# adaLN blocks as TensorE's stationary operand in the first stage of a decoder layer

## The diff under test

For the seven blocks, `ada_column` loads each 128 x 128 piece of the block as stationary operand and multiplies it with one column of `c_act`, eight times for each of two column sets, and the sums stand in PSUM as columns at once. The row, its copy on ScalarE and the turn are gone. The order of TensorE's work is adapted. On VectorE two weight subtractions (`group_low(1, 0)` and `group_low(0, 2)`) move behind the second set of columns.

```diff
-            def ada_row_sum(q):
+            def ada_column(q):
                 pe.wait_ge(s_ada[q], 16)
                 pe.wait_ge(s_cact, 1)
-                row = ada_row_ps[ADA_BY_PE.index(q)]
-                for k in range(8):
-                    ins = mm(row, c_act[:, k:k + 1], ada_start[q][:, k, :], start=(k == 0), stop=(k == 7))
-                ins.then_inc(s_ada_row, 1)
-
-            def ada_turn(q):
-
-                i = ADA_BY_PE.index(q)
-                pe.wait_ge(s_ada_rowed, i + 1)
                 for m in range(2):
-                    at = i * ADA_W + m * P
-                    ins = mm(ada_cols(ADA_ORDER[q], m), ada_row[:, at:at + P], ones[0:1, 0:1], start=True, stop=True)
+                    for k in range(8):
+                        ins = mm(ada_cols(ADA_ORDER[q], m), ada_start[q][:, k, m * P:(m + 1) * P], c_act[:, k:k + 1],
+                                 start=(k == 0), stop=(k == 7))
                 ins.then_inc(s_ada_mm, 1)
...
             for d in range(8):
                 square_sum(0, d)
-            ada_row_sum(0)
+            ada_column(0)
             for d in range(8):
                 square_sum(1, d)
-            ada_row_sum(1)
-            ada_row_sum(2)
-            ada_turn(0)
-            ada_turn(1)
-            ada_row_sum(3)
-            ada_turn(2)
-            ada_turn(3)
-            ada_row_sum(5)
+            for q in (1, 2, 3, 5):
+                ada_column(q)
             pair_step(0, 0)
-            ada_row_sum(6)
-            ada_turn(5)
-            ada_row_sum(7)
-            ada_turn(6)
+            ada_column(6)
+            ada_column(7)
             ada_sum(ADA_ORDER[4])
-            ada_turn(7)
...
-            def ada_row_copy(q):
-                i = ADA_BY_PE.index(q)
-                act.wait_ge(s_ada_row, i + 1)
-                fn(ada_row[:, i * ADA_W:(i + 1) * ADA_W], ada_row_ps[i], ACT.Copy).then_inc(s_ada_rowed, 1)
...
-            for q in range(4):
-                ada_row_copy(q)
             group_hi(0, 0)
             set_hi(0)
-            ada_row_copy(5)
             ada_scale(4)
             scale_t1()
             group_hi(0, 1)
             set_hi(4)
             snapshot(0, 0)
-            ada_row_copy(6)
             group_hi(1, 0)
             group_hi(0, 2)
-            ada_row_copy(7)
             modulate_x22()
...
             modulated(x_b12, 0)
             ada_tree(4)
             group_low(0, 1)
-            group_low(1, 0)
-            group_low(0, 2)
             first_columns(1)
             modulated(x_b21, 1)
+            group_low(1, 0)
             set_low(1)
...
             set_low(2)
             gate_sum(0)
+            group_low(0, 2)
             dve.wait_ge(*made("x12", 4))
             difference(t3, x_b22, x_b12)
```

More of the change, by code:

```diff
@@ L56 @@
 ADA_BY_PE, ADA_BY_DVE = (0, 1, 2, 3, 5, 6, 7), (4,)
-ADA_ROWS = len(ADA_BY_PE)
 ADA_ORDER = (4, 5, 0, 1, 6, 7, 2, 3)
@@ L118, in reduced @@
 def reduced(e):
-    return ADA_BY_DVE.index(ADA_ORDER.index(e)) + 1 if e < ADA_FIRST else e + 1 - ADA_ROWS
+    return ADA_BY_DVE.index(ADA_ORDER.index(e)) + 1 if e < ADA_FIRST else e + 1 - len(ADA_BY_PE)
 def conv_tile(g, j):
@@ L364, in kernel_program @@
         ada_start = [sb(f"ada_start{j}", kb, [8, ADA_W]) for j, kb in enumerate((88, 96, 104, 112, 120, 128, 136, 168))]
-        ada_row = sb("ada_row", 66, [ADA_ROWS * ADA_W])[0:1]
         SLOTS_R, SLOTS_L = (120, 128, 136, 148, 156, 164, 176, 184), tuple(range(24, 88, 8))
@@ L493, in kernel_program @@
         psU = ctx.enter_context(nc.psum_tensor("psU", [P, T], F32))
-        ada_row_ps = [psG[0:1, a, b, 0:ADA_W] for a, b in ((0, 0), (0, 1), (1, 0), (1, 1), (1, 0), (1, 1), (1, 0))]
         def sem(name):
@@ L521, in kernel_program @@
         s_xback = [sem(f"x_again{j}") for j in range(2)]
-        s_ada_row, s_ada_rowed, s_ada_a, s_ada_red, s_ada_mm, s_ada_done, s_cols, s_g1 = (sem(n) for n in (
-            "ada_row_summed", "ada_row_copied", "ada_scaled_act", "ada_reduced", "ada_summed", "mod_written", "scale_columns", "gate1_column"))
+        s_ada_a, s_ada_red, s_ada_mm, s_ada_done, s_cols, s_g1 = (sem(n) for n in (
+            "ada_scaled_act", "ada_reduced", "ada_summed", "mod_written", "scale_columns", "gate1_column"))
         s_sq, s_acc, s_ms, s_rt, s_rstd, s_xr, s_hhi = (sem(n) for n in (
```

## The computation

```python
c_act = jax.nn.silu(c)                                   # (1, 1024)
mod = (c_act @ w_ada[l] + b_ada[l]).reshape(b, 9, 1024)  # w_ada: 1024 x 9216
sh1, sc1, g1, sh2, sc2, g2, sh3, sc3, g3 = [mod[:, i] for i in range(9)]
h = rmsnorm(x, norm1_w[l]) * (1 + sc1) + sh1
x = x + 0.5 * g1 * swiglu(h, ffn1_w_gu[l], ffn1_w_down[l])   # SwiGLU_1, d_ff 2816
...                                                          # mixer, SwiGLU_2, final norm
```

## The kernel as it stood

| | |
|---|---|
| median of 3 runs | 1560.7 us (1556.26 to 1561.09) |
| profiled execution | 1559.33 us |
| its span on the slowest core (core 3) | 1557.5 us (other cores 1538.9 to 1552.7) |
| mean granted TensorE clock, core 3 | 0.982 |
| TensorE matmul busy | 1498.8 us, 96% of the span |
| VectorE, ScalarE, GpSimd busy | 56%, 39%, 28% |
| chain of waits, 0 to 112 us: `ada_row_sum` (L918), `ada_start` transfer, `set_lo` (L1748) | 19.0%, 16.6%, 10.5% |

### One profiled run, no edit

The page is one execution under the profiler, slowest core; times in us unless marked ns, Lnnn a source line. Parts: engine busy times, 40 slices in busy tenths (PEclk is TensorE's granted clock), DMA queues, the critical chain, the costliest instruction groups (busy, mean ns, idle before and its releaser), DMA issues.

```text
span 1557.5 us, 17517 instructions; the slowest of 8 cores (1538.9 to 1557.5 us)
## 1 busy us (share of the span) xinstructions
PE 1498.8 (96%) x6884; PEld 1210.7 (78%) x6884; DVE 872.0 (56%) x1072; ACT 614.7 (39%) x760; POOL 439.5 (28%) x236
## 2 busy tenths in 40 slices
PE   6889999999999999999899999999999999998997
PEld 2568888888888788888678888888888888865876
DVE  3855555555322655337843433567566666576875
ACT  3643333333333312124543232345543444355764
POOL 0047677777775112134424332000000000000000
PEclk9999999999999999999999999999999999999877
DMA  9236656565223932223221111233323321177990
GB/s 297 92 94 196 183 184 190 185 187 176 82 81 106 305 103 97 76 61 92 67 96 41 54 41 55 76 103 128 101 95 95 118 99 68 68 261 279 315 319 14
DMA packets 54465, 205.53 MB, mean 132 GB/s; under 512 B 6128, under 2 KB 7280, under 8 KB 47088
## 3 DMA queue, kind: packets, MB, share of 16 engines
q1 hardware_dynamic: 54384, 204.42, 41.4%
HBM read 191.81 MB, written 12.58 MB: 131 GB/s over the span
## 4 chain that ended last, share of the span: by engine, by line
PE 82%; DVE 8%; ACT 3%; DMA 3%; issue 2%; POOL 1%; SPq 0%; DVEq 0%; ACTq 0%; POOLq 0%
PE psG L819 12%; PE psG L821 12%; PE psG L820 12%; PE psG L897 8%; PE psG L898 8%; PE psG L899 8%; PE psS L805 3%; PE psG L1215 2%; PE psG L1217 2%; PE psG L1216 2%; PE psU L1109 2%; PE psU L1034 2%; PE psG L918 1%; PE psU L1072 1%; PE psU L1054 1%
## 5 line engine op out<-in xcount | busy, mean ns | idle before, releaser
L897 PE MATMUL psG<-set_hi,w_l 128*128 128x512 f32 x616 | 244.3, 397 | 11.3 <-DVE set_lo L1748 5.3
L819 PE MATMUL psG<-h_hi,w_lo 128*128 128x512 f32 x592 | 243.6, 412 | 4.4 <-POOL w_lo L2352 1.7
L898 PE MATMUL psG<-set_lo,w_h 128*128 128x512 f32 x616 | 240.9, 391 | 0.0
L899 PE MATMUL psG<-set_hi,w_h 128*128 128x512 f32 x616 | 240.8, 391 | 0.0
L821 PE MATMUL psG<-h_hi,w_hi 128*128 128x512 f32 x592 | 231.3, 391 | 0.0
L820 PE MATMUL psG<-h_lo,w_hi 128*128 128x512 f32 x592 | 230.8, 390 | 0.0
L2375 POOL TENSOR_TENSOR w_l<-w_x,w_h 128x1024 fp32r<-128x1024 f32 (+1 forms) x82 | 176.5, 2155 | 108.7 <-ACT w_h L1292 108.7
L2352 POOL TENSOR_TENSOR w_lo<-w_raw,w_hi 128x1024 fp32r<-128x1024 f32 (+1 forms) x46 | 103.0, 2239 | 220.3 <-ACT w_hi L1254 220.3
L1254 ACT ACTIVATE w_hi<-w_raw 128x1024 fp32r<-128x1024 f32 (+1 forms) x69 | 69.5, 1007 | 207.7 <-PE psG L821 189.0
L897 PEld LDWEIGHTS psG<-set_hi,w_l 128*128 128x128 f32 x616 | 116.5, 189 | 37.2 <-issue 9.5
L819 PE MATMUL psG<-hid_hi,w_lo 128*128 128x512 f32 x352 | 137.8, 391 | 3.4 <-POOL w_lo L2352 1.8
(11 more groups left out here) (298 smaller groups left out, 2388.1 us busy)
## 6 DMA issues: line engine op xcount, KB each, us to landing
piece_raw<-in_w_pieces SPq DMA_DIRECT2D x45, 1024.0 KB, 9.6
ada<-in_w_ada SPq DMA_DIRECT2D x56, 512.0 KB, 6.2
w_x<-in_w_gu SPq DMA_DIRECT2D x44, 512.0 KB, 7.3
side_raw<-in_w_side SPq DMA_DIRECT2D x38, 512.0 KB, 3.6
w_raw<-in_w_win SPq DMA_DIRECT2D x37, 512.0 KB, 4.4
hid_raw<-hid_keep SPq DMA_DIRECT2D x22, 512.0 KB, 6.6
ada_start<-in_w_ada SPq DMA_DIRECT2D x8, 1024.0 KB, 27.5
w_raw<-in_w_dn SPq DMA_DIRECT2D x16, 512.0 KB, 6.3
```

Source lines behind the costliest of these rows:

```text
L819: mm(out_, w_lo[:, j, k, :], hk[:, half(t)], start=(k == 0), stop=False)
L897: mm(out_, wl[:, k], s_hi[j][:, k], start=first, stop=False, skip_group_check=not opens)
L898: mm(out_, wh[:, k], s_lo[j][:, k], start=False, stop=False, skip_group_check=not opens)
L899: ins = mm(out_, wh[:, k], s_hi[j][:, k], start=False, stop=(k == 3), skip_group_check=not opens)
```

## A guess before measuring

The prediction took TensorE's serial adaLN work as the bound where the change acts. First columns about 6 us late, another 6 for later blocks and first product, and 1 for the moved subtraction made +13 us: 1574 us, range 1558 to 1584.

## Timing with the edit

Slower: a run takes 0.76% more time than it did.

The changed kernel took 1574.6 us (median of 11 executions) against 1560.8 us before (median of 11). The ratio is 1.0076, with a 95% interval of 1.0053 to 1.0098: slower by 0.8%, or 13.8 us by the medians. The ratio leaves out the executions in which the cores of one die ran at a clearly lower clock, and the medians hold them. In a second comparison, on another chip, the same change gave 1.0089 (1.0045 to 1.0133).

A forecast was written before the change was run, and what follows sets the result against it.

The forecast's parts named there:

- The main cause: TensorE in the adaLN blocks: one-column matmuls read as idle, so its granted clock falls to half; the larger term.
- Price of a block at half clock: TensorE, one adaLN block of 32 one-column matmuls at half clock: 7 us instead of 4.3, at most double.
- Price of a block at full clock: TensorE, one adaLN block: 32 new records take 4.3 us against 4.07 before, 0.2 us more per block.
- case of an unharmed clock: Whole kernel with TensorE at full clock: blocks about 1 us, moved subtraction about 1.2 us; +2 us, about 1563 us.
- Where the clock falls: TensorE, three adaLN blocks in a row, some 13 us: clock falls within the second; first columns about 6 us late.
- The later blocks: TensorE behind the first columns: the fifth block, first product and last two blocks add another 6 us.
- VectorE's order: Two moved VectorE subtractions: one fits in the 2.00 us wait for `set_hi`, the other adds about 1.2 us.
- The step: The prediction's passage on VectorE's moved subtractions: one fits in the `set_hi` wait, the other puts 1.2 us into the chain.
- The sum: Whole kernel at the fallen clock: 6, 6 and 1 us together +13 us, 1574 us; slower by over 0.3%, chance 0.60.
- The strongest case for the other side: TensorE keeps 2.4 GHz, records 0.11 us, 3.5 us a block: 1559 us; chances 0.33 within 0.3%, 0.07 faster.

## Looking back

### Why the prediction was right, and where its terms missed

The prediction was 1574 us (1558 to 1584), slower because TensorE's clock falls; the time was 1574.6 us, against 1560.8 before, 0.8% slower.

**The main cause, right.** The prediction took it that one-column matmuls, which are nearly all weight loads, would read as idle, and that TensorE's clock would fall. On its slowest core the changed kernel runs most of 22 to 88 us at a granted clock of 0.50, which is 1.2 GHz, although TensorE has no gap between 38 and 78 us. That the columns are the reason, and not the loads, was shown by streaming the same `c_act` column 128 times in each of the same matmuls: from the second square sums to the second modulation columns the clock stayed at 0.81 or above, a block (one 1024 x 256 piece of `w_ada`) took 3.7 to 3.9 us instead of 5.6 to 6.2, the second modulation columns came at 59 to 62 us instead of 75 to 80, and cores 0 to 3, on a chip where only cores 6 and 7 lag, took 1551.3 us against 1551.2 for the kernel before. With 32 columns the clock still fell and the loss stayed (1563.4 us there). At equal clock the three forms cost the same: with 1, 32 or 128 columns a record followed the other after 0.112 us at 2.4 GHz. The Trainium skill, "TensorE: Matmul & The Clock Gate", section "What's actually happening", says that a monitor gates TensorE's clock by how busy the engine has been. Taken by TensorE's busy share, the trace does not agree, and the measurement decides: with records back to back, 22.40 us busy of 22.40, the clock was 0.51 from 40 to 62 us.

**Price of a block at half clock, right.** The prediction estimated 7 us. Measured were 6.8 us: 0.213 us from one record's start to the next, 32 records to a block.

**Price of a block at full clock, missed.** The prediction scaled four records of a short group, 0.13 us each, up to 4.3 us for 32. Long runs are denser: 0.112 us a record, 3.6 us a block, against 4.07 for a row sum and its turns. So the prediction's case of an unharmed clock, a loss of 2 us, was too dark. The change's matmuls are cheaper than what they replace as long as the clock holds: with 128 columns the second modulation columns came 3.2 us earlier than in the kernel before.

**Where the clock falls, missed.** The prediction put the fall into the second of three blocks in a row, with the first block and the square sums behind it at full clock. The clock was already at half in the first block, which stands alone between two groups of square sums, or right behind it, and the second group took 8.6 to 10.2 us instead of 7.1. With 128 moving columns in this one block the square sums took 7.03 us on every core and the median core ended 3.7 us earlier. A part of the low clock in the first block itself is older than the change: in the kernel before, four of the eight cores took 5.0 to 5.2 us for that row sum and the other four 3.5. Of the 8.2 us by which the first columns came late (medians of eight cores), the first block has 1.5 and the square sums 2.3, where the prediction had 0.2 for both; the three blocks have 4.1, where it had nearly 6. The two errors made up for each other in part.

**The later blocks, right.** The prediction put the fifth block, the first product and the last two blocks at another 6 us; the second columns moved by 6.4 more than the first.

**VectorE's order, right place, wrong size.** The step said that one moved subtraction fits in a wait and the other adds 1.2 us. With that order alone the kernel before went from 30.4 to 32.2 to 33.2 us between the second columns and the first `up` sum, and cores 0 to 3 ended 2.0 us later. The subtraction that fitted held up the product (1, 0): TensorE waited 3.5 us for it and then ran at least half of its matmuls at half clock. The product held up ScalarE's snapshot, and VectorE then waited 0.7 to 1.7 us for the `set_hi` behind it. With the order undone in the changed kernel the stage got its 30.4 us back and the large loss stayed (13.1 us above the kernel before), so it is a side cost.

**The sum.** Predicted were 13 us. In the traces the stage moved by 17 us, 4 more than the sum: 2.2 up to the first columns, 0.4 from there to the second, 1.4 behind them. The medians of all executions moved by 13.8 us, and in a second profiled execution of the changed kernel the stage moved by 14.8 us. The closeness of 1574 to 1574.6 is therefore partly luck: terms that missed in both directions, and a loss that differed by 2 us between two executions. The slowest core is also set by the clock of the last 150 us.

**The strongest case for the other side** had two conditions: that weight loads keep the clock up and that long runs are denser. The second was true, 0.112 us a record where it had 0.11; the first was not, and the first decides.

### What to carry to other kernels

In this kernel, matmuls that load 128 columns and stream one kept TensorE busy in the profile and let its clock fall to 0.50; what that costs is paid by all that TensorE runs behind them, here also by square sums that the change did not touch (9 to 10 us instead of 7.1). Before such a form replaces a streaming one, look at the granted clock of the stretch, and not only at the instructions' lengths at full clock. Where the form is wanted, repeating the moving column 128 times (stride 0) behind the same load kept the clock at 0.81 or above here. It cost nothing: the records followed each other after 0.112 us at full clock with 128 columns as with one. Repeating it 32 times did not keep the clock.

### What the hardware showed that was not expected

- Repeating the moving column 128 times made TensorE's blocks faster than leaving it single: 3.7 to 3.9 us against 5.6 to 6.2 us a block.
- With the 128 columns, all eight cores showed a granted clock of 0.81 in a part of 38 to 58 us, and the cores of a die did so together: cores 0 to 3 for about 15 us (the first product's matmuls started 0.26 us apart in it, 0.23 at full clock), cores 4 to 7 for 8 to 9 us. In the kernel before, this stretch was at 1.00. The Trainium skill, "TensorE: Matmul & The Clock Gate", section "Seeing it yourself", tells of a current limit that sets a die to 13/16 of the clock once a third core of it runs dense matmuls. The 0.81 and the cores of a die moving together agree with it. Its condition does not fit all of this case: from 100 to 1300 us all eight cores of the kernel before had TensorE busy for about 99% of the time, and their granted clock was 1.00. No run here varied the number of cores.
- The time between matmul starts with a 128-column fp32 load goes with the clock, 0.112 us a record at full clock, 0.133 at 0.81 and 0.213 at half, so weight loads slow down with it as much as streaming does (0.23 and 0.43 us from start to start with 512 columns).
